# Two weight sums of each Strassen pair formed by accumulating transfers from GpSimd

### What is the reference?

```python
hf = jnp.einsum('btd,df->btf', rms_norm(x, g_ffn), w_up)          # 2048 -> 8192
x = x + jnp.einsum('btf,fd->btd', jnp.square(jax.nn.relu(hf)), w_down)   # 8192 -> 2048
```

### Which lines change?

The first sum (top right block added to bottom right) and the third (top left added to top right) are no longer made by VectorE. When a pair's block has landed, GpSimd asks for a transfer that reads the other block from HBM again and adds it to what lies in the buffer. ScalarE waits for these transfers by two semaphores; VectorE keeps the second and the fourth sum. SyncE's waits on sums are renumbered. The waits for the loads that the first sum carried stand with GpSimd and with the fourth sum.

```diff
@@ -291,6 +291,7 @@
         h_ready, hl_ready = sem("h_ready"), sem("hl_ready")
         t_raw, t_hi, t_lo = sem("t_raw"), sem("t_hi"), sem("t_lo")
         f_raw = [sem(f"f_raw{b}") for b in range(4)]
+        sum_in = k_full[0:2]
         f_sum, f_hi, f_lo, up_done, down_done = sem("f_sum"), sem("f_hi"), sem("f_lo"), sem("up_done"), sem("down_done")
         c_first, scaled_done, combined_done = sem("c_first"), sem("scaled_done"), sem("combined_done")
         d_out = [sem(f"d_out{g}") for g in range(2)]
@@ -331,6 +332,10 @@
         def scaled_count(n, q):
 
             return 4 * n + q + 1
+
+        def added(c, j, r):
+
+            return sum_in[r], 16 * (NPG // NKS * NB + pair_count(c, j) + 1)
 
         def after_5(n):
             return 5 * n + 1
@@ -563,13 +568,13 @@
                 return f_lo, op_count(c, i) + 1
 
             def sums_of(c, j, n):
-                return f_sum, 4 * pair_count(c, j) + n
+                return f_sum, 2 * pair_count(c, j) + n
 
             def up_blocks(c, j):
                 if j == 0:
-                    after = [lo_of(c - 1, UPS + 4), lo_of(c - 1, UPS + 6), lo_of(c - 1, UPS + 5), lo_of(c - 1, UPS + 7), sums_of(c, 0, 3)]
+                    after = [lo_of(c - 1, UPS + 4), lo_of(c - 1, UPS + 6), lo_of(c - 1, UPS + 5), lo_of(c - 1, UPS + 7), sums_of(c, 0, 1)]
                 else:
-                    after = [lo_of(c, 4), lo_of(c, 5), sums_of(c, 0, 4), lo_of(c, 6), sums_of(c, 1, 3)]
+                    after = [lo_of(c, 4), lo_of(c, 5), sums_of(c, 0, 2), lo_of(c, 6), sums_of(c, 1, 1)]
                 top, bottom = slice(0, KB), slice(KB, KD)
                 for r, (ks, m) in enumerate(((top, 0), (top, 1), (bottom, 1), (bottom, 0), (bottom, 1))):
                     block(c, 5 * j + r, lambda: w_up_v[:, ks, bass.ds(P * (CF * c + 2 * j + m), P)], after[r])
@@ -578,7 +583,7 @@
                 if isinstance(c, int) and c == 0:
                     after = [(lo_done, U_F + 3), (lo_done, U_F + 4), (lo_done, U_F + 4), (lo_done, U_F + 4)]
                 else:
-                    after = [lo_of(c, PROD + 4), sums_of(c, 1, 4), lo_of(c, PROD + 5), lo_of(c, PROD + 6)]
+                    after = [lo_of(c, PROD + 4), sums_of(c, 1, 2), lo_of(c, PROD + 5), lo_of(c, PROD + 6)]
                 after += [lo_of(c, UPS + 2), lo_of(c, UPS + 1), lo_of(c, UPS + 3), lo_of(c, UPS)]
                 for d in range(DOWNS):
                     block(c, 10 + d, lambda: w_down_v[one(c), :, :, 2 * P * d:2 * P * (d + 1)].rearrange("a p k c -> p (a k) c"), after[d])
@@ -700,6 +705,14 @@
             pool.wait_ge(k_out, 16 * NH)
             pool.wait_ge(v_out, 16 * NH)
             accumulate(0, KD // 2 - 2)
+
+            with pool.Fori(1, NC) as c:
+                for j in range(2):
+                    b = BLOCKS[j]
+                    for r, (ks, m, pos) in enumerate(((slice(0, KB), 1, 5 * j + 2), (slice(0, KB), 0, 5 * j + 1))):
+                        pool.wait_ge(f_raw[b[r + 1]], load_count(c, pos))
+                        pool.dma_start(RB[b[r + 1]].rearrange("p (k c) -> p k c", c=P), w_up_v[:, ks, bass.ds(P * (CF * c + 2 * j + m), P)],
+                                       accum_op=ALU.add).then_inc(sum_in[r], 16)
             pool.wait_ge(up_done, UPS * (NC - 1))
             pool.memset(ACC[:, :], 0.0)
             pool.drain()
@@ -1043,8 +1056,10 @@
 
                 act.wait_ge(*slot_free(c, i))
                 b = op_block(i)
-                if i < UPS and i % PROD in (1, 2, 4, 5):
-                    act.wait_ge(f_sum, 4 * pair_count(c, i // PROD) + {1: 1, 2: 2, 4: 3, 5: 4}[i % PROD])
+                if i < UPS and i % PROD in (1, 4):
+                    act.wait_ge(*added(c, i // PROD, i % PROD // 4))
+                elif i < UPS and i % PROD in (2, 5):
+                    act.wait_ge(f_sum, 2 * pair_count(c, i // PROD) + i % PROD // 5 + 1)
                 else:
                     act.wait_ge(f_raw[b], load_count(c, op_load(i)))
                 nc.scalar.activation(RING_H[SLOT[i]], RB[b], ACT.Copy).then_inc(f_hi, 1)
@@ -1586,13 +1601,6 @@
                 m, s = QUARTERS[n]
                 hidden_lo(c, 2 * j + m, half[s], CF + 2 * CF * (c - 1) + 4 * j + n + 1)
 
-            def sum_1(c, j):
-
-                b = BLOCKS[j]
-                for r in (1, 2):
-                    dve.wait_ge(f_raw[b[r]], load_count(c, 5 * j + 3 - r))
-                V.tensor_tensor(RB[b[1]], RB[b[1]], RB[b[2]], ALU.add).then_inc(f_sum, 1)
-
             def sum_2(c, j):
 
                 b = BLOCKS[j]
@@ -1600,15 +1608,11 @@
                 dve.wait_ge(f_lo, op_count(c, PROD * j + 1) + 1)
                 V.tensor_tensor(RB[b[1]], RB[b[1]], RB[b[0]], ALU.add).then_inc(f_sum, 1)
 
-            def sum_3(c, j):
-
-                b = BLOCKS[j]
-                V.tensor_tensor(RB[b[2]], RB[b[2]], RB[b[0]], ALU.add).then_inc(f_sum, 1)
-
             def sum_4(c, j):
 
                 b = BLOCKS[j]
                 dve.wait_ge(f_lo, op_count(c, PROD * j + 3) + 1)
+                dve.wait_ge(f_raw[b[3]], load_count(c, 5 * j + 3))
                 V.tensor_tensor(RB[b[3]], RB[b[3]], RB[b[1]], ALU.add).then_inc(f_sum, 1)
 
             def combine(c, j, dst, src, bank, products_done):
@@ -1645,7 +1649,6 @@
                 if j:
                     quarter_lo(c, j - 1, 2)
                 ring_lo(c, g + 3)
-                sum_3(c, j)
                 if j:
                     quarter_lo(c, j - 1, 3)
                 dve.wait_ge(c_first, n + 1)
@@ -1661,8 +1664,6 @@
                 dve.drain()
                 scaled_quarter(j, 1)
                 ring_lo(c, g + 7)
-                if j == 0:
-                    sum_1(c, 1)
                 quarter_lo(c, j, 0)
                 dve.wait_ge(combined_done, after_6(n))
                 combine(c, j, quarter(j, 0, 1), quarter(j, 0, 1), 1, 6)
@@ -1698,7 +1699,6 @@
                         V.tensor_tensor(XL[:, 0:KB, HT:T], XLF[:, 0:KB, HT:T], XH[:, 0:KB, HT:T].bitcast(F32),
                                         ALU.subtract).then_inc(t_lo, 1)
                     if d == DOWNS - 2:
-                        sum_1(c + 1, 0)
                         ring_lo(c + 1, 0)
                     if d == DOWNS - 1:
                         ring_lo(c + 1, 1)
```

### Where does the old version spend its time?

One profiled execution on the slowest core, in us unless ns is written; L12 is line 12 of the kernel. 1 busy time (PEld: TensorE's weight loads), 2 busy tenths in 40 slices (PEclk: granted clock), 3 DMA queues, 4 the chain that ended last, 5 costly groups with the idle time before them and its releaser, 6 DMA issues.

```text
span 2355.3 us, 50247 instructions
## 1 busy us (share of the span) xinstructions
PE 2288.4 (97%) x19990; PEld 2218.2 (94%) x19990; DVE 1605.8 (68%) x2034; ACT 853.7 (36%) x1194; POOL 156.8 (7%) x196
## 2 busy tenths in 40 slices
PE   7999999999999999999999999999999999999996
PEld 6999898989888999999999999999999999999985
DVE  7259888988884598666566566566566566566553
ACT  5223443344354333243243243243333233233244
POOL 0011111111104031000000000000000000000012
PEclk8999999999999999999999999999999999999998
DMA  7358999889875342333333343343343343343332
GB/s 242 95 177 255 315 320 315 300 296 317 304 277 197 103 133 65 99 110 97 117 117 87 116 125 82 114 125 89 107 126 95 100 134 96 91 133 100 94 111 82
DMA packets 386828, 368.47 MB, mean 156 GB/s; under 512 B 12243, under 2 KB 350580, under 8 KB 385572
## 3 DMA queue, kind: packets, MB, share of 16 engines
q1 hardware_dynamic: 359684, 295.38, 40.7%
q0 software_dynamic: 18608, 67.64, 8.3%
q10 hardware_dynamic: 8448, 4.20, 0.6%
HBM read 354.22 MB, written 12.94 MB: 156 GB/s over the span
## 4 chain that ended last, share of the span: by engine, by line
PE 69%; DVE 12%; ACT 6%; issue 6%; DMA 4%; DVEq 1%; SPq 1%; POOL 0%; ACTq 0%; POOLq 0%
PE PS L1819 36%; PE PS L1823 18%; ACT WH L1050 4%; PE PS L2227 3%; DMA RAW<-in_w_up 3%; DVE WL L1578 3%; PE PS L2229 3%; PE PS L2228 3%; PE PS L1962 2%; DVE SC L1295 1%; DVE RAW L1606 1%; DVE KR L1293 1%; DVE RAW L1612 1%; DVEq L1635 1%; DVE HF L1617 1%
## 5 line engine op out<-in xcount | busy, mean ns | idle before, releaser
L1050 ACT ACTIVATE WH<-RAW 128x1024 fp32r<-128x1024 f32 x338 | 351.1, 1056 | 789.7 <-PE PS L1823 521.4
L1578 DVE TENSOR_TENSOR WL<-RAW,WH 128x1024 fp32r<-128x1024 f32 x338 | 413.2, 1222 | 139.6 <-ACT WH L1050 137.9
L1819 PE MATMUL PS<-XH,WH 128*128 128x260 f32 x1952 | 409.6, 291 | 16.5 <-DVE XL L1231 6.0
L1819 PE MATMUL PS<-HH,WH 128*128 128x260 f32 x2048 | 413.0, 283 | 3.1 <-DVE HL L1583 3.1
L1823 PE MATMUL PS<-HH,WL 128*128 128x260 f32 x2048 | 412.3, 282 | 0.0
L1819 PE MATMUL PS<-HL,WH 128*128 128x260 f32 x2048 | 411.6, 282 | 0.0
L1823 PE MATMUL PS<-XH,WL 128*128 128x260 f32 x1952 | 394.0, 283 | 0.0
L1819 PE MATMUL PS<-XL,WH 128*128 128x260 f32 x1952 | 394.0, 283 | 0.0
L1681 DVE TENSOR_TENSOR A<-A,PS 128x520 f32<-128x520 f32 x256 | 177.1, 695 | 273.5 <-PE PS L1823 272.7
L1819 PEld LDWEIGHTS PS<-XH,WH 128*128 128x128 f32 x1952 | 301.6, 190 | 33.8 <-issue 21.0
L1819 PEld LDWEIGHTS PS<-HH,WH 128*128 128x128 f32 x2048 | 315.2, 188 | 3.4 <-issue 2.7
(11 more groups left out here) (314 smaller groups left out, 3017.5 us busy)
## 6 DMA issues: line engine op xcount, KB each, us to landing
RAW<-in_w_up SPq DMA_DIRECT2D x158, 512.0 KB, 4.2
KR<-in_cache_k POOLq DMA_DIRECT2D x128, 512.0 KB, 5.1
VR<-in_cache_v SPq DMA_DIRECT2D x128, 512.0 KB, 6.4
RAW<-in_w_down SPq DMA_DIRECT2D x128, 512.0 KB, 4.4
RAW<-in_w_in SPq DMA_DIRECT2D x82, 512.0 KB, 5.5
RAW<-in_w_out SPq DMA_DIRECT2D x32, 512.0 KB, 4.8
xT_spill<-A SPq DMA_DIRECT2D x1, 4160.0 KB, 17.2
VR<-xT_spill SPq DMA_DIRECT2D x16, 260.0 KB, 3.5
```

Source lines behind the costliest of these rows:

```text
L1050: nc.scalar.activation(RING_H[SLOT[i]], RB[b], ACT.Copy).then_inc(f_hi, 1)
L1578: V.tensor_tensor(RING_L[SLOT[i]], RB[op_block(i)], RING_H[SLOT[i]].bitcast(F32), ALU.subtract).then_inc(f_lo, 1)
L1819: mm(dsts[c], wh(k), x[:, k, c * HT:(c + 1) * HT], start=first and n == 0 and x is xh, stop=False)
```

### How long did it take before?

| | before |
|---|---|
| time, median of 3 | 2356.46 us |
| profiled execution | 2356.93 us, span 2355.3 us |
| granted TensorE clock, mean | 0.991 |
| busy: TensorE / VectorE / ScalarE / GpSimd | 2288.4 / 1605.8 / 853.7 / 156.8 us |
| ScalarE, rounded part of an operand (line 1050) | 338 times, mean 1056 ns |
| VectorE, remainder of an operand (line 1578) | 338 times, mean 1222 ns |
| transfers: mean rate, time of software queue | 156 GB/s, 8.3% of 16 engines |

### Faster or slower?

The kernel now needs 5.6% more time.

The changed kernel takes 2485.75 us (median of 4 runs, 2481.97 to 2496.66) against 2355.38 us before (4 runs): 1.0557 times as long, 95% interval 1.0538 to 1.0576. That is 130 us more, where 145 were forecast (2,500 us).

The account below looks back on a forecast made before the run. TensorE, busy almost without gaps, was taken as the bound. Waits of 7.0 and 3.4 us make 10.4 us a chunk, 156 us over 15 chunks, less 11 given back: about 2,500 us, range 2,400 to 2,620; slower 0.89.

Parts of the forecast that it names:

- Where TensorE would wait: Twice a chunk, for operands late through the first sum's transfer: 7.0 us in the second pair, 3.4 us in the first.
- L - 1.5 us: Second pair: operand 8, wanted at 1551.3, comes at 1547.16 + L + 1.06 + 1.22 + 0.3; TensorE stands 7.0 us.
- L - 5.1 us: First pair: TensorE, free at 1528.28, waits for 1519.67 + L + 1.06 + 1.22 + 0.70 + 0.5; 3.4 us.
- handoffs: Allowance in the chain for passing work between engines: 0.3 us in the second pair, 0.5 us in the first.
- the third sum's transfer would fit in: The other accumulating transfer, for operand 4, has about three more products of time and should just fit.
- The size of L: Landing time of GpSimd's accumulating 512 KB transfer, estimated at 8.5 us, up from plain page loads of 5.1 us.
- What was given back: Waits of TensorE for remainders, 11.5 us in all, one to a pair; 11 us or little more could return.
- VectorE's relief: Two sums less on VectorE, 1.22 us each, give back 11 us; if only this shows, about 2,345 us; faster 0.06.

### Why was the prediction right, and which terms were off?

**The main cause, shown.** The change costs 130 us because it puts a transfer of some 6.8 us (6.45 to 7.17) in the place of a VectorE sum of 1.23 us, on the chain from the landing of a weight block to the second operand of each pair. With the first sum alone formed by the transfer the loss was 136 us; with the third alone the kernel was 13 us faster than before (2344.25 against 2357.41 us). Each of these two runs has half of the 31 MB of added reads and half of GpSimd's requests, so neither costs time as such, and SyncE's loads of the up weights land about as fast as before (4.2 us before and after, 4.3 us with the third sum alone).

**Where TensorE would wait: right.** The prediction said that it would stand ahead of the second product of the second pair for L - 1.5 us, with L the time of the transfer, and ahead of the first product of the first pair for L - 5.1 us, behind an addition that VectorE does after the late remainder. With the measured means of L, 6.9 and 6.7 us, that gives 5.4 and 1.6 us; the trace has 5.8 and 1.7 us, at just these two places of the loop and no other. The sum had no term for the 0.6 us from a block's landing to GpSimd's request. In the second pair that is most of the rest; in the first pair handoffs taken 0.5 us too long stood in for it. That the third sum's transfer would fit in was right too.

**The size of L: too large.** It was taken as 8.5 us, worked up from plain transfers of 5.1 us for the short runs and for reading the target. It is 6.8 us in the mean for the first transfer of a pair (8.5 us is near the 7.9 us that both have in the median, but the second is not on the chain). So the waits make 113 us and not 156. With the adding left out of both transfers this first one took 5.4 us, and 47 us of the loss went. The Trainium skill, page "DMA: Bandwidth & Descriptors", section "Anatomy of one DMA — SWDGE (gpsimd) path", puts a transfer asked for by GpSimd at 2.0 us plus its bytes over 436 KB a microsecond. That would be some 3.2 us for 512 KB, an estimate by the page. The traces here have 5.1 us in the median for runs of 4 KB before the change (3.4 us at the least), 5.4 us in the mean for runs of 512 B and 6.8 us with adding, and they decide.

**The clock: left out.** The prediction counted only the time that TensorE would stand. After the 5.8 us of idle time the granted clock was 0.50 for the next 16 matmuls or so, which then started 0.22 us apart in place of 0.12; busy time grew by 29 us over 15 chunks with the same count of matmuls. The shorter wait, of 1.7 us, did not do it. With the long wait filled by matmuls that nothing reads, the clock stayed at 1.00 and the kernel took 15 us less. That is less than 29 us because the filling matmuls ended 0.4 us too late in each chunk, and because 7.9 us of small waits came back that the slow matmuls had hidden. With the adding left out of the transfers the long wait was 4.0 us and busy time still grew by 28 us, so this price did not shrink with the wait. The Trainium skill says in "TensorE: Matmul & The Clock Gate", part 1, that the array's clock is gated to half after the engine has been idle and set free again by work. The trace agrees, with 1.00 ahead of the wait, 0.50 after it and 1.00 again.

**What was given back: the size near, its reason in half.** VectorE's relief was put at 11 us or little more, from 11.5 us of small waits read as one to a pair. The trace before has both of a chunk in the second pair, ahead of its third and of its sixth product. With only the third sum moved, those ahead of the sixth went (11.5 to 5.6 us); the kernel was 13 us faster in the median, of which the trace accounts for some 6. In the changed kernel those ahead of the third product are gone too, but not by the relief: with the clock held at 1.00 by filling matmuls they were there again, in 7.9 us of small waits. So VectorE's relief is worth some 6 us by the traces, and the rest of the 11.5 us was hidden by the slow matmuls.

The sum: 113.0 us of waits, less 11.5, plus 28.9 of slower matmuls is 130.4 us, which is what the runs show. The forecast of 145 was near it in part by luck: a transfer taken as too slow stood in for a clock that was not thought of.

### What carries over to other kernels?

A transfer can take the place of an engine's operation only where its latency fits into the time until the result is needed: the same transfer of 6.8 us gained 13 us for a sum needed three products later and lost 136 us for a sum needed at once. So ask of each of the moved operations, one by one, what it waits for and who waits for it, and move only those with slack. When a wait of several microseconds on TensorE is forecast, look for its price in the clock afterwards as well: here it was 28 to 29 us over 15 chunks, for waits of 4.0 us as for waits of 5.8 us.

### What did the runs show of the hardware?

- An accumulating transfer of 512 KB in runs of 512 B, asked for by GpSimd, lands 6.4 to 7.3 us after its request when no second one is asked for behind it (median 6.8, 30 of them, with the third sum alone moved), and GpSimd is busy for 1.54 us with it. Two asked for in a row without adding take 5.7 us in the median, against 7.9 with adding, and 0.88 us of GpSimd each. The page counts 1,040 packets of the software queue for a transfer with adding and 144 for one without. GpSimd's plain page loads in runs of 4 KB took 0.53 us of it.
- TensorE's clock fell to half behind idle times of 5.8 us (granted 0.50) and of 3.9 us (0.58 from its end over 3.7 us) and stayed at 1.00 behind one of 1.3 us.
- 46 matmuls with their weight loads more in TensorE's loop made its instructions be fetched again: 2.85 in place of 1.06 MB, and an idle time of 4.5 us that ended in "issue" at the head of the loop. The kernel lost 174 us to before, where the change without them lost 130. The Trainium skill, "Runtime: NRT & Kernel Launch", section "Instruction fetch mechanics", gives TensorE an instruction memory that is refilled in blocks of 16 KiB. The 109 transfers more, with 1.79 MB, are of just that size.
